# Which engine empties the last corner product of a row, and in what order the first half of weights is used

## The diff under test

1. The order of the products is B11, B21, B22, T1, T3, T4, T2. T4 takes B21's bank 1 and is still taken by VectorE, one low part earlier in its list; T2 comes seventh, in bank 2, and is still taken by ScalarE, in the same place of its list (after T3 and one half), so it now waits for the seventh product.
2. The first half of each phase goes bank by bank, wide and narrow together: banks 3 and 0, then 1, then 2. Bank 1 waits for VectorE's T4, bank 2 for ScalarE's T2.
3. The two `w_down` chunks of a phase change places, so that the first products need the first of the two only; the t_sum waits for the second.
4. In the last unit of a layer the first pair's folding moves from VectorE to GpSimd, ScalarE scales the four sums by the norm factor, and GpSimd adds them to h by four DMAs. VectorE's four folds and the two times two `by_token` from these sums go away; `add_block(0)` waits for the DMAs instead.
5. In the last unit the products of `acc` are laid so that the bank pair of `down` block 0 holds ScalarE's products alone, and B21 and B22 are taken later; `down` waits for less before block 0. ScalarE waits before the squares of blocks 0 and 1 for the first phase's `stage` alone.

```diff
-        B11, B21, B22, T1, T3, T2, T4 = range(CORNERS)
+        B11, B21, B22, T1, T3, T4, T2 = range(CORNERS)
-        BY_BANK = ((0, 3), (0, 0), (0, 1), (1, 3), (1, 0), (1, 1), (0, 2), (1, 2))
+        BANKS_FIRST = ((3, 0), (1,), (2,))
-        Q_CHUNK = (5, 4)
+        Q_CHUNK = (4, 5)
...
 # GpSimd, between the last unit's two phases
+                p1, p7, p6, p5 = sums[0]
+                for k, (dst, src) in enumerate(((p6, p1), (p7, p6), (p6, p5), (p5, p7))):
+                    pool.wait_ge(first_folded, 4 * l + k + 1)
+                    pool.tensor_tensor(dst, dst, src, ALU.add).then_inc(first_folded, 1)
+                for k, (held, t, j) in enumerate(((p1, 0, 0), (p6, 0, 1), (p7, 1, 0), (p5, 1, 1))):
+                    pool.wait_ge(first_scaled, 4 * l + k + 1)
+                    pool.sem_inc(stage_seen, 1)
+                    pool.dma_start(h[:, t, j * BLK:(j + 1) * BLK], held, accum_op=ALU.add).then_inc(first_added, 16)
...
 # ScalarE, unit(): both kinds of unit, then the last one
-                    take(0, T2, tps[:, 1, :])
+                    take(0, T2, tps[:, 2, :])
                     gate_low(lambda: halves_used(act, l, M_UNIT + 7, v))
...
-                    go(23, 24)
+                    p1, p7, p6, p5 = sums[0]
+                    go(17, 20)
+                    for k, (held, t) in enumerate(((p1, 0), (p6, 0), (p7, 1), (p5, 1))):
+                        go(20 + k, 21 + k)
+                        if k == 0:
+                            silu(u)
+                        act.wait_ge(first_folded, 4 * l + (2, 4, 5, 5)[k])
+                        copy(held, held, ACT.Copy, scale=rstd["ffn"][:, t:t + 1]).then_inc(first_scaled, 1)
...
-                act.wait_ge(stage_free, phases(l, UNITS - 2, 1) + 2)
                 for j in range(N_BLK - 1):
                     squares(l, j, N_BLK + j + 1)
+                    if j % 2 == 0:
+                        act.wait_ge(stage_free, phases(l, UNITS - 2, j // 2) + 2)
...
 # VectorE, unit()
-                    go(12, 15)
-                    from_bank(0, T4, tps[:, 2, :])
+                    go(12, 14)
+                    from_bank(0, T4, tps[:, 1, :])
+                    go(14, 15)
...
-                    if ends:
-                        corners_summed(0, 0)
-                        corners_summed(0, 1)
...
-                        go(27, 30)
-                        from_bank(1, T4, acc[1][:, 0, :])
+                        go(27, 29)
+                        from_bank(1, T4, acc[0][:, 1, :])
+                        go(29, 30)
...
-                    go(22, 24)
-                    corners_summed(0, 2)
-                    corners_summed(0, 3)
+                    go(22, 23)
                     up_sum(u)
+                    go(23, 24)
                     gated(u)
                     go(24, 26)
-                    from_bank(1, B21, acc[0][:, 1, :])
                     dve.wait_ge(g_hi, UNITS * l + UNITS)
                     lo(xa[1][:, 0:4, :], conv[:, :, :], xa[0][:, 0:4, :]).then_inc(g_lo, 1)
                     go(26, 27)
-                    from_bank(1, B22, acc[1][:, 0, :])
-                    go(27, 30)
-                    from_bank(1, T4, tps[:, 2, :])
+                    from_bank(1, B21, acc[1][:, 0, :])
+                    from_bank(1, B22, acc[1][:, 1, :])
+                    go(27, 28)
+                    from_bank(1, T4, tps[:, 1, :])
+                    go(28, 30)
...
 # TensorE
+                    if i == 0:
+                        for fs in BANKS_FIRST:
+                            wide(fs)
+                            ins = narrow(fs)
+                        ins.then_inc(w_used, 1)
+                        return
...
-                        if f == 2:
+                        if f == 1:
                             pe.wait_ge(h_taken, kept(l, v, second, 0))
                         else:
-                            pe.wait_ge(staged, taken(l, v, second, {3: 2, 0: 3, 1: 4}[f] - TAKES))
+                            pe.wait_ge(staged, taken(l, v, second, {3: 2, 0: 3, 2: 4}[f] - TAKES))
...
                 pe.wait_ge(staged, taken(l, UNITS - 2, 1, 2))
-                pe.wait_ge(h_taken, kept(l, UNITS - 2, 1, 2))
                 for j in range(N_BLK):
+                    if j == 1:
+                        pe.wait_ge(h_taken, kept(l, UNITS - 2, 1, KEEPS))
```

More of the change, by code:

```diff
@@ L589, in load_unit @@
                                     (rows(w_up, l, 4 * k, 4, u * BLK + D_FF * second, BLK), CHUNK, BLK))
-                        for q in (1, 0):
+                        for q in range(2):
                             load_at(l, v, PHASE_CHUNKS * second + Q_CHUNK[q],
@@ L1108, in unit @@
                     tap_2(u)
-                    go(17, 23)
-                    silu(u)
+                    if not ends:
+                        go(17, 23)
+                        silu(u)
                     if not ends:
@@ L1128, in unit @@
                     go(26, 28)
-                    take(1, T1, acc[1][:, 1, :])
+                    take(1, T1, acc[0][:, 1, :])
                     go(28, 29)
@@ L1132, in unit @@
                     go(29, 30)
-                    take(1, T2, tps[:, 1, :])
+                    take(1, T2, tps[:, 2, :])
                 first_unit()
@@ L1764, in corners_summed @@
                     else:
-                        dve.wait_ge(corner_folded, 8 * l + 4 * second + k)
+                        dve.wait_ge(corner_folded, 4 * l + k)
                     dve.tensor_tensor(dst, dst, src, ALU.add).then_inc(corner_folded, 1)
@@ L1865, in _ @@
                     if j < 2:
-                        p1, p7, p6, p5 = sums[0]
-                        add_block(l, bd + j, j, ((p1, p7), (p6, p5))[j])
+                        if j == 0:
+                            dve.wait_ge(first_added, 64 * l + 64)
+                        add_block(l, bd + j, j)
                     elif j == 2:
@@ L2469, in x_half, with wide, narrow @@
                     hi, lo = halves(l, m, v)
[L2471 to L2476, removed]
+                    def wide(fs=range(4)):
+                        for k in range(2):
+                            for f in fs:
+                                kt = 2 * i + k
+                                ins = pe.matmul(bank(f, kt == 0), hi[:, k * BLK + f * P:k * BLK + (f + 1) * P],
+                                                x_both[:, kt, :, :].rearrange("p a s -> p (a s)"),
+                                                start=kt == 0, stop=kt == KT - 1)
                         return ins
-                    def narrow():
+                    def narrow(fs=range(4)):
                         for k in range(2):
-                            for f in range(4):
+                            for f in fs:
                                 ins = pe.matmul(bank(f, False)[:, S:2 * S], lo[:, k * BLK + f * P:k * BLK + (f + 1) * P],
@@ L2536, in unit @@
                     pe.wait_ge(h_taken, kept(l, v, 0, 1))
-                    product(0, T2, tps[:, 1, :])
+                    product(0, T4, tps[:, 1, :])
                     pe.wait_ge(h_taken, kept(l, v, 0, 2))
-                    product(0, T4, tps[:, 2, :])
+                    product(0, T2, tps[:, 2, :])
                     for i in range(8):
@@ L2544, in unit @@
                     product(1, B11, acc[0][:, 0, :])
-                    product(1, B21, acc[0][:, 1, :])
-                    product(1, B22, acc[1][:, 0, :])
-                    product(1, T1, acc[1][:, 1, :])
                     if not ends:
+                        product(1, B21, acc[0][:, 1, :])
+                        product(1, B22, acc[1][:, 0, :])
+                        product(1, T1, acc[1][:, 1, :])
                         pe.wait_ge(staged, taken(l, v, 1, 1))
@@ L2551, in unit @@
                         pe.wait_ge(h_taken, kept(l, v, 1, 1))
-                        product(1, T2, acc[0][:, 1, :])
+                        product(1, T4, acc[0][:, 1, :])
                         pe.wait_ge(h_taken, kept(l, v, 1, 2))
-                        product(1, T4, acc[1][:, 0, :])
+                        product(1, T2, acc[1][:, 0, :])
                         return
+                    product(1, B21, acc[1][:, 0, :])
+                    product(1, B22, acc[1][:, 1, :])
+                    product(1, T1, acc[0][:, 1, :])
                     pe.wait_ge(t_done, JOBS * l + (JB["p"] + T_BANKS))
                     product(1, T3, tps[:, 0, :])
-                    product(1, T2, tps[:, 1, :])
-                    product(1, T4, tps[:, 2, :])
+                    product(1, T4, tps[:, 1, :])
+                    product(1, T2, tps[:, 2, :])
                 jobs_split(l, JB["ffn_norm"] + 5)
@@ L2574, in _ @@
                             pe.wait_ge(p_landed, 16 * l + 16)
-                            pe.wait_ge(staged, taken(l, UNITS - 2, 1, TAKES))
-                            pe.wait_ge(h_taken, kept(l, UNITS - 2, 1, KEEPS))
```

(3 more changed lines are left out.)

12 lines of the change are left out of this document (8 added, 4 removed).

## The program it belongs to

```
u  = rms_norm(h, norm_mix_g) @ w_in            # pooling mixer and latent attention share it
h += concat(y_pool, y_att) @ w_out
g, up = rms_norm(h, norm_ffn_g) @ w_up         # split in two, D_FF = 5632 each
h += (silu(causal_conv3(g) + conv_b) * up) @ w_down
h += (p @ w_ple) * sigmoid(rms_norm(h, norm_ple_g) @ w_ple_gate)
```

## The kernel as it stood

| what | value |
|---|---|
| launches | 2177.0, 2174.41, 2176.81 us |
| the profiled execution | 2174.93 us, its span 2173.1 us |
| TensorE, weight load | 2130.9 us (98%), 1831.9 us (84%) |
| VectorE, ScalarE, GpSimd | 1786.8 us (82%), 1295.6 us (60%), 183.4 us (8%) |
| granted TensorE clock | 0.999 |
| DMA | 448.53 MB, mean 206 GB/s |
| one unit of the loop | about 65 us of the span |

### Profiler output for the unedited kernel

One profiled execution on the slowest core, in us unless ns is written; L12 is line 12 of the kernel. 1 busy time (PEld: TensorE's weight loads), 2 busy tenths in 40 slices (PEclk: granted clock), 3 DMA queues, 4 the chain that ended last, 5 costly groups with the idle time before them and its releaser, 6 DMA issues.

```text
span 2173.1 us, 33763 instructions
## 1 busy us (share of the span) xinstructions
PE 2130.9 (98%) x11406; PEld 1831.9 (84%) x11406; DVE 1786.8 (82%) x2162; ACT 1295.6 (60%) x1730; POOL 183.4 (8%) x274
## 2 busy tenths in 40 slices
PE   9999999999999999989999999999999999999898
PEld 8898888888888888878898988888888888888786
DVE  5797569999999998987557875799999999988964
ACT  6555556656656656655554654566666656656554
POOL 2000001101101101100000000101001101101011
PEclk9999999999999999999999999999999999999999
DMA  8745557678778677775556455487677677678662
GB/s 266 213 136 175 181 173 233 209 220 245 213 231 246 204 225 232 220 224 186 181 179 183 136 175 194 154 258 214 211 232 237 218 240 228 203 226 243 201 213 97
DMA packets 256343, 448.53 MB, mean 206 GB/s; under 512 B 17388, under 2 KB 52828, under 8 KB 256136
## 3 DMA queue, kind: packets, MB, share of 16 engines
q1 hardware_dynamic: 231976, 402.72, 54.3%
q0 software_dynamic: 23552, 43.72, 11.5%
q10 hardware_dynamic: 736, 1.07, 0.2%
HBM read 403.42 MB, written 2.10 MB: 187 GB/s over the span
## 4 chain that ended last, share of the span: by engine, by line
PE 84%; DVE 8%; issue 4%; ACT 2%; DMA 1%; DVEq 0%; POOL 0%; POOLq 0%; ACTq 0%
PE acc L2474 13%; PE tps L2474 11%; PE acc L1984 10%; PE acc L1986 10%; PE acc L1985 10%; PE acc L2482 7%; PE tps L2482 6%; DVE w_lo L1657 4%; PE acc L2165 3%; PE tps L2165 3%; DVE h L1627 2%; PE tps L1986 2%; PE tps L1985 2%; PE tps L1984 2%; PE tps L2175 1%
## 5 line engine op out<-in xcount | busy, mean ns | idle before, releaser
L1657 DVE TENSOR_TENSOR w_lo<-raw,w_hi 128x1024 fp32r<-128x1024 f32 x600 | 711.5, 1218 | 99.0 <-ACT w_hi L1043 98.8
L1043 ACT ACTIVATE w_hi<-raw 128x1024 fp32r<-128x1024 f32 x600 | 615.4, 1056 | 290.6 <-DMA raw<-in_w_down 124.5
L1272 DVE TENSOR_TENSOR w_lo<-raw,w_hi 128x1024 fp32r<-128x1024 f32 (+1 forms) x288 | 341.9, 1211 | 146.7 <-ACT w_hi L769 141.3
L769 ACT ACTIVATE w_hi<-raw 128x1024 fp32r<-128x1024 f32 (+2 forms) x287 | 290.0, 1044 | 173.7 <-PE acc L1986 123.8
L2474 PE MATMUL tps<-xa,w_hi 128*128 128x512 f32 x1280 | 314.1, 392 | 13.9 <-DVE h L1627 13.9
L2474 PE MATMUL acc<-xa,w_hi 128*128 128x512 f32 x1280 | 313.7, 392 | 1.6 <-DVE h L1627 0.7
L2474 PEld LDWEIGHTS tps<-xa,w_hi 128*128 128x128 f32 x1280 | 233.7, 188 | 66.4 <-issue 19.4
L2474 PEld LDWEIGHTS acc<-xa,w_hi 128*128 128x128 f32 x1280 | 233.8, 188 | 53.5 <-DVE h L1627 9.2
L1984 PE MATMUL acc<-w_hi,xb_hi 128*128 128x512 f32 x560 | 220.5, 394 | 1.0 <-ACT pw L1161 1.0
L1986 PE MATMUL acc<-w_lo,xb_hi 128*128 128x512 f32 x560 | 218.1, 389 | 0.0
L1985 PE MATMUL acc<-w_hi,xb_lo 128*128 128x512 f32 x560 | 217.9, 389 | 0.0
(11 more groups left out here) (274 smaller groups left out, 3271.4 us busy)
## 6 DMA issues: line engine op xcount, KB each, us to landing
raw<-in_w_up SPq DMA_DIRECT2D x176, 1024.0 KB, 5.8
raw<-in_w_down SPq DMA_DIRECT2D x88, 1024.0 KB, 11.2
raw<-in_w_out SPq DMA_DIRECT2D x32, 1024.0 KB, 5.0
raw<-in_w_ple_gate SPq DMA_DIRECT2D x32, 1024.0 KB, 5.0
raw<-in_w_in SPq DMA_DIRECT2D x21, 1024.0 KB, 5.2
corner_b<-stage POOLq DMA_DIRECT2D x80, 256.0 KB, 8.4
corner<-stage POOLq DMA_DIRECT2D x80, 256.0 KB, 8.0
raw<-in_w_ukv SPq DMA_DIRECT2D x8, 1024.0 KB, 5.4
```

Source lines behind the costliest of these rows:

```text
L769: copy(w_hi[:, half_of(m), 0:n], raw[:, c % RAW_SLOTS, at:at + n], ACT.Copy).then_inc(hi_done, 1)
L1043: copy(w_hi[:, half_of(m), :], raw[:, c % RAW_SLOTS, half * HALF:(half + 1) * HALF], ACT.Copy).then_inc(hi_done, 1)
L1272: dve.tensor_tensor(w_lo[:, half_of(m), 0:n], raw[:, c % RAW_SLOTS, at:at + n], w_hi[:, half_of(m), 0:n].bitcast(F32), ALU.subtract).then_ ...
L1657: dve.tensor_tensor(w_lo[:, half_of(m), :], raw[:, slot, half * HALF:(half + 1) * HALF], w_hi[:, half_of(m), :].bitcast(F32), ALU.subtract ...
```

## Timing with the edit

Run time went down by 0.71%.

Four launches of the changed kernel took 2160.43 to 2160.82 us, median 2160.65, against 2176.62 before: a ratio of 0.9929, 95% interval 0.9911 to 0.9946, so 16 us or 0.7% faster. The profiled executions differ by 14.5 us, 2174.93 to 2160.43, and so do the spans, 2173.1 to 2158.6.

A forecast was written before the change was run, and what follows sets the result against it. TensorE works 98% of the span, some 42 us of gaps, mainly waits for VectorE, which is behind. Loop 8.1 plus seams 3.6 make 11.7 us off 2174.93: 2163, range 2147 to 2177, its own account 2156 to 2171 (0.42).

The forecast's parts named there:

- T4 and the banks: Loop, second phase's start: T4 one low part earlier, bank 1 in time, the 0.72 us wait gone with 0.4 in hand.
- VectorE's delay through ScalarE: Loop: T2 waits for the seventh product, so VectorE's low part after T4 and what follows come 0.86 us later.
- The rival in which both bank waits vanish: Loop: VectorE's 0.86 us delay does not come about, the loop gives 22 us instead of 8, 2149; chance 0.13.
- The other phase: Loop, phase after the second: loses nothing and takes 31.98 us, which with 32.48 makes a unit of 64.46.
- The loop's 8.1 us: The 18 loop units: a gain of 0.32 to 0.56 us each, taken as 0.45, 8.1 us in all.
- The chunks' exchange: Loop, after the second phase: ScalarE needs only the first w_down chunk, which gives 0.35 us of delay back.
- The folds: Last unit: four folds on GpSimd, 1.2 us each, in which VectorE stands still, 4.8 us per layer.
- The sign named for this: Profile: four GpSimd additions per layer with VectorE instructions of over 2 us beside them.
- The rival of folds without a price: Seam: VectorE keeps its 4.8 us per layer, 9.6 us more gain, 2153.5; chance 0.18.
- the prediction's sentence on a pair without exclusion: Folds: if VectorE and GpSimd did not exclude each other, the sum would be the second rival's.
- The seam: Last unit to first product after the last turn: 2.4 us gained in the first layer, some 1.2 in the second.
- The slower case: Loop: ScalarE's wait for the seventh product, 1.36 us, passes to VectorE at both phase ends; 27 us, 2190; chance 0.13.

The follow-up runs named there:

- e6: The changed kernel with all eight wide matmuls of each phase's first half before the eight narrow ones, T4 and T2 still exchanged; 2167.55 us.
- e1: The changed kernel with ScalarE doing gate_low before it takes T2 in the first phase; 2144.21 us.
- e9: The changed kernel with ScalarE waiting for both w_down chunks before the first product's half, order of loads and slot release kept; 2175.89 us.
- e2: The changed kernel with the two w_down chunks of a phase back in the old order; 2191.4 us.
- e11: The changed kernel with one load per phase, a w_up chunk, waiting for one low part more before its slot is released, narrow wait kept; 2178.16 us.
- e3: The changed kernel without GpSimd's four folds, so the first pair's sums are wrong; 2152.45 us.
- e10: The changed kernel with gate_low before T2, the four folds on VectorE, and one more ScalarE half before tap_2 in every unit; 2136.63 us.

## Afterwards

### Why the prediction came out right

It said 2163, range 2147 to 2177, and 2156 to 2171 for its own account; measured were 2160.65. The order of events came out as it was told, and two prices did not: the seam's gain was too small by 2.2 us and the chunks' exchange was worth far more than its 0.35 us per unit. Step by step:

- **T4 and the banks.** Predicted: taken 0.08 us after the phase's start, bank 1 free with 0.4 us in hand. Measured 0.1 us, no wait. e6 puts the bank-by-bank part at 0.48 us per unit, all of it in the phases that begin with the gate projection. That T4's earlier place was needed beside it is argued and not shown.
- **VectorE's delay through ScalarE.** Predicted 0.86 us, measured a pause of 0.78, and the phase behind it 32.53 us where 32.48 was worked out. e1 shows that this is the cause. The rival in which both bank waits vanish is what the same change gives once these two calls are exchanged: it was a matter of one line, and I had given it 0.13 as if it were a question of reading.
- **The other phase.** 31.98 predicted, 31.89 measured; so a unit 64.46 against 64.42. The loop's 8.1 us against 8.5 is nearer than it should be: the 18 units gave 7.5 us, 0.41 each where 0.45 was taken, and 1.0 us came from the last units' first phases, for which the sum has no term. The 65.02 us of before were those of four units at the end of the first layer; over all 18 it was 64.86.
- **The chunks' exchange.** I had it as what gives back 0.35 us. The sum was right because with the exchange in place VectorE no longer stands behind ScalarE's wait for w_down (a pause of 0.75 us per unit before, none after), but the part's worth was mis-stated: without the narrow wait the whole gain is gone (e9), and the release in order is worth another 15 to 17 us (e2 less e9, e11). The prediction did not see that the second part of the exchange was needed at all.
- **The folds.** Priced at 4.8 us of standing still for VectorE, measured 4.15, in full at the seam (e3). The price stands only behind the row of a single VectorE operation that waited for GpSimd; there was no case of short operations in a row, and they turned out to alternate with the folds. This is what the Trainium skill states in "SBUF — State Buffer", section "Who interferes with whom", and the runs agree: VectorE operations with two SBUF inputs and GpSimd additions that read SBUF took turns, 1.5 us for an operation of 0.42. The sign named for this, VectorE instructions of over 2 us, did not show: the four beside the folds took 1.5 us each. The rival of folds without a price fell; it is the first of the rivals, 2153.5, that the prediction's sentence on a pair without exclusion means, and not the second.
- **The seam.** Predicted 2.4 and 1.2 us, measured 3.4 and 2.4. Of the 2.2 us missing in the sum, 1.3 are the folds' 0.65 us less in both layers, which e3 shows to pass through in full. In the first layer block 0's turn was predicted 47.5 us after the phase's start, 0.2 later than before; it came after 46.87, 0.5 earlier. The rest lies between the turns of blocks 0 and 1 and was not taken apart. ScalarE's wait of 4.70 us for GpSimd is gone as foretold; it now waits 2.41 us for h. The DMAs into h landed 3.2 us after their issue (median) and not 8.4, which changed nothing, since VectorE did not wait for them.
- **The slower case** came up only with a part undone (e2, and e11 by 0.15%); as made, the change leaves VectorE no delay of 1.36 us.

### What to carry to other kernels

When the instruction that ends a wait is moved to another engine, look at what is queued behind it there: ScalarE's copy was cheap, but the four instructions behind it fed the engine that was short of time, and exchanging two independent calls was worth as much as the whole change. When weights go through a ring of slots and the loads are issued in order, the last readers should release the slots in that order too; in this kernel, with little time in hand, a release one instruction late cost 17 us of 2160. Additions in SBUF that are taken from a full VectorE and given to GpSimd aren't taken away, if VectorE has operations with two SBUF inputs at that time: here it stood still for 4.15 us, and the additions would have taken it 2.87.

### What the runs showed of the hardware

- Four GpSimd additions of 128x512 in float32, beside four VectorE operations of 0.42 us, took 6.58 us, and the VectorE operations 5.81 instead of 1.66: 1.04 us lost for each addition. On VectorE the four additions take 2.87 us.
- Wide and narrow matmuls in small groups cost nothing that shows here: with the first half bank by bank a phase still lasts 31.8 us (e1; 31.79 in every loop phase of e10), the same as 8 x 2.78 and 7 x 1.36 us from the rows of before.
- A microsecond in the release of one slot became about a microsecond in each unit (17.5 us in 18 units, e11).
